# Products with constants on TensorE in the waits for a norm

## The edit

A new function issues a number of products of the matrix of ones with 256 columns of loaded constants into one PSUM bank. Nothing reads them. It is called in five places: ahead of ffn(0), ahead of ffn(2), ffn(3) and ffn(4) behind the sums of their norm, and behind the sums of the norm of the pool mixer. The products wait for nothing.

```diff
--- before.py
+++ after.py
@@ -651,6 +651,11 @@
                     ins = mm(bank(7, 0, T), ones[:], hsq[:, k, :] if n == 1 else sq[:, k, :], k == 0, k == KB - 1)
                 ins.then_inc(ms_ready, 1)
 
+            def keep_clock(count, b=5):
+
+                for _ in range(count):
+                    mm(bank(b, 0, T), ones[:], cols[:, 0:T], True, True)
+
             def ffn(n):
 
                 base = n * FFN_ITERS
@@ -735,6 +740,7 @@
             norm_sums(0)
             first_rows()
 
+            keep_clock(6)
             pe.wait_ge(mods_ready, 1)
             ffn(0)
             ffn(1)
@@ -934,12 +940,15 @@
             for i in range(2, 8):
                 project("ssd_out", i, 8, so_evicted, 0, xbc, 16, 128)
             norm_sums(4)
+            keep_clock(7)
             ffn(2)
             norm_sums(5)
+            keep_clock(11)
             ffn(3)
 
 
             norm_sums(6)
+            keep_clock(8)
             pe.wait_ge(boh_in, 32)
             mm(psum[0:HEADS, 6, 0:BSTEP], relx[0:BUCKETS + 1, :], boh[0:BUCKETS + 1, :], True, True) \
                 .then_inc(brow_done, 1)
```

## The computation

```python
def rmsnorm(x, g):
    xf = x.astype(jnp.float32)
    y = xf * lax.rsqrt(jnp.mean(xf * xf, axis=-1, keepdims=True) + EPS)
    return (y * g.astype(jnp.float32)).astype(x.dtype)

def modulate(x, g, shift, scale):
    return rmsnorm(x, g) * (1 + scale) + shift

def swiglu(u, wg, wu, wd):
    return (jax.nn.silu(u @ wg) * (u @ wu)) @ wd
...
        x = x + 0.5 * m[:, 2] * swiglu(modulate(x, norm_g[i, 0], m[:, 0], m[:, 1]),
                                       ffn_w_gate[i, 0], ffn_w_up[i, 0], ffn_w_down[i, 0])
```

## Baseline

| what | value |
|---|---|
| median of 3 runs | 3089.16 us (3086.47 to 3093.55) |
| profiled execution, its time | 3088.0 us |
| profiled execution, span | 3085.1 us |
| mean granted TensorE clock | 0.936 of full |
| TensorE busy | 84% of the span |
| VectorE busy | 71% |
| ScalarE busy | 35% |

### Profiler output for the unedited kernel

How to read it: one execution, slowest core, us unless ns; L and a number is a source line. 1 busy time by engine, 2 the same in 40 slices (tenths; PEclk the granted TensorE clock), 3 DMA queues, 4 the chain that set the end, 5 groups by cost and what they waited for, 6 DMA issues and landing times.

```text
span 3085.1 us, 37413 instructions
## 1 busy us (share of the span) xinstructions
PE 2604.5 (84%) x13854; PEld 1978.6 (64%) x13854; DVE 2183.9 (71%) x3896; ACT 1074.0 (35%) x2248; POOL 738.9 (24%) x683
## 2 busy tenths in 40 slices
PE   7999999998999999899876788767786788876656
PEld 5999998886899899899762355324553245532212
DVE  6886866649368878678228766797667966689675
ACT  4434333324243434433322333223432244332221
POOL 0000000005000000000004434344433443344553
PEclk9999999999999999999888898999899998999878
DMA  7766963330369689389449999999999999999997
GB/s 311 266 231 239 369 241 140 112 134 2 130 237 363 258 316 365 138 329 360 161 146 420 409 418 409 420 419 419 421 421 420 411 407 400 420 422 421 421 419 325
DMA packets 137015, 977.06 MB, mean 317 GB/s; under 512 B 15517, under 2 KB 15525, under 8 KB 18992
## 3 DMA queue, kind: packets, MB, share of 16 engines
q0 software_dynamic: 91088, 661.23, 52.7%
q1 hardware_dynamic: 44496, 308.06, 26.2%
q10 hardware_dynamic: 1296, 6.04, 0.5%
HBM read 974.21 MB, written 1.06 MB: 316 GB/s over the span
## 4 chain that ended last, share of the span: by engine, by line
PE 50%; DMA 24%; DVE 14%; issue 5%; ACT 5%; POOL 1%; DVEq 0%; ACTq 0%; POOLq 0%
PE psum L625 49%; DMA rows<-in_peer,eidx 23%; DVE rows L2294 3%; DVE yacc L1587 2%; DVE arena L1732 1%; PE psum L628 1%; ACT L1132 1%; DVE wlow L1584 1%; DVE arena L1584 1%; POOL rows L2427 1%; DVE rep L2083 1%; DVE arena L1590 1%; ACT u L1132 0%; ACT dots L1132 0%; DMA arena<-in_ada_t 0%
## 5 line engine op out<-in xcount | busy, mean ns | idle before, releaser
L625 PE MATMUL psum<-rows,diag 128*128 128x512 f32 x1440 | 791.3, 692 | 347.4 <-ACT diag L1132 340.9
L2294 DVE CUSTOM_DVE_ANT_0 rows<-rows,h2tok 128x1024 f32<-128x1024 f32 x512 | 626.7, 1225 | 334.1 <-DMA rows<-in_peer,eidx 326.2
L2427 POOL DMA_INDIRECT rows<-in_peer,eidx x512 | 618.2, 1207 | 959.6 <-PE psum L625 560.7
L625 PEld LDWEIGHTS psum<-rows,diag 128*128 128x128 f32 x1440 | 292.5, 216 | 777.9 <-ACT diag L1132 493.8
L625 PE MATMUL psum<-u_hi,whigh 128*128 128x256 f32 x1760 | 505.3, 287 | 20.9 <-DVE u_lo L1587 18.1
L625 PE MATMUL psum<-u_lo,whigh 128*128 128x256 f32 x1760 | 501.6, 285 | 0.0
L625 PE MATMUL psum<-u_hi,wlow 128*128 128x256 f32 x1760 | 501.3, 285 | 0.0
L1584 DVE TENSOR_TENSOR wlow<-wring,whigh 128x2048 fp32r<-128x2048 f32 x165 | 377.1, 2289 | 120.9 <-ACT whigh L1132 115.3
L1132 ACT ACTIVATE whigh<-wring 128x2048 fp32r<-128x2048 f32 x165 | 314.1, 1908 | 173.0 <-PE psum L625 132.5
L1132 ACT ACTIVATE dots<-dots 128x2 f32<-128x2 f32 x256 | 52.2, 204 | 891.7 <-DVE dots L2294 891.5
L625 PEld LDWEIGHTS psum<-u_hi,whigh 128*128 128x128 f32 x1760 | 340.8, 194 | 24.1 <-issue 19.3
(11 more groups left out here) (274 smaller groups left out, 3231.1 us busy)
## 6 DMA issues: line engine op xcount, KB each, us to landing
arena<-in_ada_t POOLq DMA_DIRECT2D x116, 1024.0 KB, 7.5
wring<-in_ffn_w_gate SPq DMA_DIRECT2D x55, 1024.0 KB, 6.3
wring<-in_ffn_w_up SPq DMA_DIRECT2D x55, 1024.0 KB, 7.1
wring<-in_ffn_w_down SPq DMA_DIRECT2D x55, 1024.0 KB, 6.5
wring<-in_w_in SPq DMA_DIRECT2D x32, 1024.0 KB
wring<-in_peer_wq SPq DMA_DIRECT2D x32, 1024.0 KB
wring<-in_ssd_w_in SPq DMA_DIRECT2D x30, 1024.0 KB, 4.8
wring<-in_w_out SPq DMA_DIRECT2D x16, 1024.0 KB
```

Of the source, the lines that this page charges most:

```text
L625: return nc.tensor.matmul(out, lhsT, rhs, start=start, stop=stop, skip_group_check=shared)
L2294: v.tensor_tensor_reduce(out=rows[:, n % SLOTS, 0:D], in0=rows[:, n % SLOTS, 0:D], in1=h2tok[:, t, :], scale=1.0, scalar=0.0, op0=ALU.mult ...
L2427: pool.indirect_dma_start(out=rows[:, n % SLOTS, :], out_offset=None, in_=A[f"peer{u // 2}"], in_offset=bass.IndirectOffsetOnAxis(ap=eidx[ ...
```

## Measured

About level: a run takes 0.13% less time than it did.

| | before | with the change |
|---|---|---|
| median of 22 runs each | 3088.11 us | 3084.80 us |
| lowest to highest | 3084.58 to 3093.55 us | 3078.55 to 3090.13 us |
| profiled execution, its time | 3088.0 us | 3085.96 us |
| profiled execution, span | 3085.1 us | 3084.2 us |

The ratio is 0.9987, with a 95% interval of 0.9981 to 0.9993: 3.3 us less by the medians, 4.0 us by the ratio, and between 2.2 and 5.9 us by its interval. That is a gain clear of the scatter, and smaller than 0.2% of the time (6.2 us).

A forecast was written before the change was run, and what follows sets the result against it. The granted clock, halved in TensorE's waits for a norm's root and reciprocal, was what could be won, mostly in the pool stage, as VectorE feeds the feed-forward starts: 3089.2 - 1.5 - 0.2 = 3087.5 us, range 3082 to 3092.

The forecast's parts named there:

- The products fit into the waits, nothing is held up: Waits behind the norms' sums: seven products, about 3.2 us, fit into 4.21 us; 6, 11, 8 fit 3.9, 5.9, 5.7 us.
- At the start of a feed-forward stage VectorE sets the pace, so the half clock costs nearly nothing: Feed-forward starts: VectorE feeds one block every 0.79 us, its three products take 0.64 us even at half clock.
- the 0.2 us for it: Feed-forward starts: the gain counted for them in the forecast sum, 0.2 us.
- VectorE's conditioning work takes a gain back there: Third feed-forward stage, ffn(2): 0.3 to 0.5 us left to win at its start, later taken back by VectorE's conditioning work.
- At most 2.1 us to win in the pool mixer, 1.5 us of it won: Pool stage: inputs ready at the bias row, 4.2 us of work at half speed; at most 2.1 us, put at 1.5 us.
- If the clock survives the 2.3 us left idle: Pool stage: condition for its gain, that the clock stays up through 2.3 us idle behind the unused products.
- The clock falls a few us later and is low when the products run densely, 3.4 us each in ffn(3) and ffn(4), 3096 us: Strongest way to slower: 6.8 us low spells in the fourth and fifth stages cost 3.4 us each; chance of slower 0.07.

## Review

### Why the prediction was right or wrong

The change puts 6, 7, 11, 8 and 7 unused products on TensorE in five waits: ahead of the feed-forward stages ffn(0), ffn(2) and ffn(3), ahead of the pool mixer and ahead of ffn(4). The time fell from 3088.1 to 3084.8 us (ratio 0.9987, 0.9981 to 0.9993); 3087.5 us was predicted, with a range of 3082 to 3092 us. The time lies in the range, but the size of the gain was missed: 1.7 us was forecast from a time before of 3089.2 us, and 3.3 us was measured (2.2 to 5.9 us by the interval). Of the 2.7 us between the forecast and the measured time 1.1 us is the median of before, lower over 22 runs than over the first three, and 1.6 us is the gain; the range was wide enough for both. The main cause of the gain is the granted clock at the start of the pool mixer. There TensorE works with nothing to wait for, and with the clock kept at full speed the stretch from the bias row (the first products of the mixer) to the next norm's sums took 14.66 us, in three profiles of three kernels; it took 16.7, 16.8 and 17.2 us in three with nothing in that wait, and 17.9 and 18.1 us in two with products of 2 columns there. A kernel with 12 such products in this one place was as fast as the whole change (3084.3 us, ratio 0.9986, 0.9977 to 0.9995), while twice the number of products, but of 2 columns, in all five places made the kernel slower than before (3091.6 us, ratio 1.0010, 1.0001 to 1.0019). So full products keep the clock up and bring a gain, and products of 2 columns did not keep it up and showed no gain. How much of the 3.3 us is the clock's is less sure, as the traces account for about two thirds of it (below).

- **"The products fit into the waits, nothing is held up": right but for ffn(0).** Seven took 3.19 us (3.2 forecast). Ahead of ffn(0) the clock fell while they ran, and six took 4.54 us, where they took 2.86 us in two kernels in which it stayed up; the first real product came 4.78 us after the start of the small transposes ahead of it, 4.51 us before. The full clock behind them made this good: from those transposes to the end of TensorE's wait at about 121 us the two profiles in which this happened took 78.3 us, the eight others 78.9 to 79.6 us. Nothing of it is seen further on: from the transposes to the sums of ffn(2) the kernel took 801.1 us with the products and 801.15 us without, averages of four and six profiles.
- **"At the start of a feed-forward stage VectorE sets the pace, so the half clock costs nearly nothing": right, though the 0.2 us for it was too little.** With the clock at full speed TensorE waits 0.17 us for each block. From the norm's sums to those of the next norm, ffn(3) took 201.87 us in four profiles with full products and 202.18 us in six without (average), and ffn(4), up to the transposes behind it, 200.26 and 200.41 us: 0.3 and 0.15 us. For ffn(2), 206.39 and 206.58 us, single profiles spread from 205.3 to 208.4 us, so that 0.2 us is not told from nothing; that VectorE's conditioning work takes a gain back there is not shown. The most in a single profile of ffn(4) was 0.7 us (200.84 against 200.14 us), with the clock at half for 5.6 us of it. Together that is 0.45 us, or 0.7 us with ffn(2) and the 0.1 us in front of it, where 0.2 us was forecast. A kernel with the products at all four feed-forward places and none ahead of the pool mixer says the same: its mean granted clock rose as much as the change's (0.9391 against 0.9350), and its time fell by 1.1 us, an amount not told from nothing (ratio 0.9995, 0.9986 to 1.0004).
- **"At most 2.1 us to win in the pool mixer, 1.5 us of it won": the mechanism was right, and the size nearly so.** From the norm's sums ahead of the mixer to those behind it three profiles with 8 products there took 23.5, 25.2 and 25.2 us, three with nothing in that wait 25.9, 25.9 and 26.2 us: on average 24.6 against 26.0 us, a gain of 1.4 us. Of this 1.1 us lies behind the start of the bias row, where the clock acts; the other 0.3 us lies ahead of it and is not explained. Two profiles with products of 2 columns took longer than those with nothing, 27.4 and 27.9 us, and if they are counted as well the gain is 2.1 us. The bound of 2.1 us was read from one execution, in which the half clock lasted 4.2 us in the stage. It was the mildest without full products: in the other two with nothing in the wait it lasted 4.5 and 5.3 us, up to 2.6 us to win, and with products of 2 columns up to 7.0 us, 3.4 us to win. With 12 full products instead of 8 the stretch took 23.7 and 23.8 us, a gain of 2.3 us.
- **"If the clock survives the 2.3 us left idle": a condition that 8 products meet only at times.** The wait of 5.65 us less 3.62 us for eight products gives 2.0 us and not 2.3 us; in the traces they left 1.8 us idle, and the clock then stayed up in one of three profiles (14.66 us) and fell behind the bias row in two (16.34 and 16.35 us). With 12, which left 0.2 to 0.4 us, it stayed up in both. Even where it falls, it falls later, and less work meets the half clock: 3.4 us in the change's own profile.
- **"The clock falls a few us later and is low when the products run densely, 3.4 us each in ffn(3) and ffn(4), 3096 us": this did not happen at that size.** In the change's profile it fell in ffn(2) at about 853.4 and was back at 856.8, still within the part that VectorE feeds. In one kernel (without the products ahead of ffn(0)) it fell in the start of ffn(4), which then took 200.60 instead of 200.14 us, a loss of 0.46 us.

By the traces the gain is 1.4 us in the pool mixer and 0.45 to 0.7 us in the rest, about 2.1 us, two thirds of it in the pool mixer (2.8 us, if the kernels with products of 2 columns count as kernels without products). That is near the 1.7 us forecast and below the measured 3.3 us. Another 0.2 us lies outside the span: a run's time less its span was 1.93 us on average over 75 runs of before and 1.72 us over the 22 of the change. It is not the clock's, as it was 1.72 to 1.74 us in every kernel with the new function, those with products of 2 columns too. The remaining 1.0 us is not attributed.

The Trainium skill, in "TensorE: Matmul & The Clock Gate", section "What's actually happening", says that the moment at which the clock changes varies with the phase of a monitor that runs freely and does not start anew with the kernel. The traces agree that the moment varies from run to run: with the same 8 products and 1.8 us idle the pool mixer was once at full clock throughout and twice 3.4 us at half.

What stays open: the products of 2 columns, undoubled, gave a ratio of 0.9994 (0.9985 to 1.0003). By the medians that is 2.5 us less than before, with the granted clock no higher (0.9347 against 0.9341). The doubled ones were slower than before, but their clock was lower (0.9323 against 0.9345) and they held up ffn(0) by 1.0 us, so they do not show that the added instructions bring nothing. A gain from them of 1 us or so is neither shown nor excluded, and could be what the sum above lacks. Partial kernels are not told apart by their times at this scatter; what each place gives is read from the traces alone, and there the parts add up to 2.1 of the 3.3 us.

### What to carry to other kernels

A wait that drops TensorE's clock costs only where TensorE sets the pace behind it: look for a stage whose inputs are all ready when it starts (here the pool mixer, 2.0 to 2.6 us with nothing in the wait), and leave alone one that another engine feeds block by block (here 0.15 to 0.3 us each on average). Unused products have to load the array and reach nearly to the end of the wait: 8 that left 1.8 us idle held the clock in one profile of three, 12 in one place did as much as 39 in five. And read the size of such an effect from several executions, as the same 8 products held the clock up in one execution and not in two others.

### What the runs showed of the hardware

- Issuing is not load. With 32 records of 2 columns, which kept TensorE issuing for 3.95 us of the wait ahead of the pool mixer (1256.11 to 1260.06), the clock fell at about 1259.3, while they were being issued, and it stayed at half until 1269.5, 7.0 us into the stage: the longest spell of all profiles there.
- The same wait does not always drop the clock. At about 121 us TensorE waits 2.32 us for VectorE in every profile; at its end or just behind it the clock fell for some 3 us in five of the ten, in three of the four with full products ahead of ffn(0) and in two of the six without. Where it fell, the stretch from there to the first transposes of the state-space mixer took 350.7 to 350.9 us instead of 349.45 us; but from before ffn(0) to the sums of ffn(2) these kernels were no slower than the others by more than 0.2 us on average (801.2 against 801.0 us). Where the 1.4 us are made up again was not traced.
